# Feed-forward head: last columns turned between the first halves of two hidden tiles, residual squares and factor moved behind the second relu

**Profiler page.** How to read it: one execution, slowest core, us unless ns; L and a number is a source line. 1 busy time by engine, 2 the same in 40 slices (tenths; PEclk the granted TensorE clock), 3 DMA queues, 4 the chain that set the end, 5 groups by cost and what they waited for, 6 DMA issues and landing times.

```text
span 681.4 us, 10906 instructions; the slowest of 8 cores (677.5 to 681.4 us)
## 1 busy us (share of the span) xinstructions
PE 657.3 (96%) x4230; PEld 575.0 (84%) x4230; DVE 493.0 (72%) x842; ACT 322.5 (47%) x509; POOL 94.6 (14%) x73
## 2 busy tenths in 40 slices
PE   4989999999999999999999999999989999999995
PEld 4988998989899898788888867668889999999993
DVE  5589979999897888767676587759666555555544
ACT  5664433743743474553433243433476444444443
POOL 2224312412323105320000011000000000000001
PEclk9999999999999999999999999999999999999998
DMA  8872523324313418664454041203547655666521
GB/s 219 231 236 75 147 67 94 99 76 147 98 63 98 148 26 170 166 136 96 99 117 99 1 154 63 63 0 94 185 142 231 216 186 186 186 189 188 186 87 62
DMA packets 66483, 87.25 MB, mean 128 GB/s; under 512 B 37368, under 2 KB 46392, under 8 KB 65784
## 3 DMA queue, kind: packets, MB, share of 16 engines
q1 hardware_dynamic: 66433, 86.57, 44.2%
HBM read 72.79 MB, written 13.80 MB: 127 GB/s over the span
## 4 chain that ended last, share of the span: by engine, by line
PE 88%; DVE 5%; DMA 3%; ACT 3%; issue 1%; SPq 1%; DVEq 0%; ACTq 0%
PE psum L245 30%; PE psum L1991 28%; PE psum L1653 5%; PE psum L1667 5%; PE psum L1374 4%; PE psum L1342 2%; PE psum L1344 2%; PE psum L1297 2%; DMA p_raw_rest<-w_kv 2%; PE psum L1289 2%; PE psum L1298 2%; PE psum L750 1%; PE psum L745 1%; DMA k_latt<-w_q 1%; PE psum L1348 1%
## 5 line engine op out<-in xcount | busy, mean ns | idle before, releaser
L245 PE MATMUL psum<-k_work_hi,p_wk_hi 128*128 128x256 f32 (+1 forms) x384 | 110.7, 288 | 2.4 <-DVE p_wk_lo L527 1.8
L245 PE MATMUL psum<-k_work_hi,p_wk_lo 128*128 128x256 f32 (+1 forms) x384 | 107.7, 280 | 0.0
L245 PE MATMUL psum<-k_work_lo,p_wk_hi 128*128 128x256 f32 (+1 forms) x384 | 107.6, 280 | 0.0
L1874 DVE TENSOR_TENSOR c_w_lo<-k_w_raw,c_w_hi 128x1024 fp32r<-128x1024 f32 x48 | 58.5, 1221 | 31.8 <-ACT c_w_hi L1792 31.8
L245 PEld LDWEIGHTS psum<-k_work_hi,p_wk_hi 128*128 128x128 f32 (+1 forms) x384 | 69.2, 180 | 4.5 <-DVE p_wk_lo L527 2.6
L245 PEld LDWEIGHTS psum<-k_work_lo,p_wk_hi 128*128 128x128 f32 (+1 forms) x384 | 69.3, 180 | 0.5
L245 PEld LDWEIGHTS psum<-k_work_hi,p_wk_lo 128*128 128x128 f32 (+1 forms) x384 | 69.3, 180 | 0.0
L245 PE MATMUL psum<-k_value_hi,k_work_hi 128*128 128x512 f32 x128 | 51.2, 400 | 0.0
L1991 PE MATMUL psum<-k_work_hi,c_w_hi 128*128 128x256 f32 x176 | 49.4, 281 | 1.5 <-ACT c_relu L1804 1.0
L245 PE MATMUL psum<-k_value_hi,k_work_lo 128*128 128x512 f32 x128 | 50.6, 396 | 0.0
L1792 ACT ACTIVATE c_w_hi<-k_w_raw 128x1024 fp32r<-128x1024 f32 x48 | 49.1, 1046 | 2.6 <-DMA k_w_raw<-w_ff 1.5
(11 more groups left out here) (266 smaller groups left out, 1880.2 us busy)
## 6 DMA issues: line engine op xcount, KB each, us to landing
k_w_raw<-w_ff SPq DMA_DIRECT2D x64, 512.0 KB, 4.8
k_work_raw<-x_t SPq DMA_DIRECT2D x32, 256.0 KB, 3.5
feat<-k_latt SPq DMA_DIRECT2D x32, 256.0 KB, 2.8
v_dram<-p_raw_rest SPq DMA_DIRECT2D x16, 256.0 KB, 3.3
k_w_raw<-w_o SPq DMA_DIRECT2D x8, 512.0 KB, 5.2
p_raw_rest<-w_kv SPq DMA_DIRECT2D x5, 612.0 KB, 6.6
p_raw_rest<-w_q SPq DMA_DIRECT2D x6, 384.0 KB, 6.5
p_wk_hi<-feat SPq DMA_DIRECT2D x4, 512.0 KB
```

Of the source, the lines that this page charges most:

```text
L245: op = nc.tensor.matmul(out, w[i], a[j], start=start and k == 0, stop=stop and k == 2, skip_group_check=shared)
L1874: nc.vector.tensor_tensor(w_lo[i % RING], raw[:, i % RAW, :], w_hi[i % RING].bitcast(F32), ALU.subtract).then_inc(w_ready, 1)
```

**Timings so far.**

| what | value |
|---|---|
| time, median of 3 runs | 681.84 us (681.1 to 682.46) |
| time of the profiled execution | 683.21 us |
| its span, slowest core (core 1) | 681.4 us; all cores 677.5 to 681.4 |
| granted TensorE clock, mean by core | 0.995 to 0.998 |
| busy share PE, DVE, ACT | 96%, 72%, 47% |
| L1792 high part of a weight (ACT), mean | 1046 ns |
| L1874 low part of a weight (DVE), mean | 1221 ns |
| L1804 relu of a hidden tile (ACT), mean | 381 ns |
| PE busy in 510 to 540, 540 to 600, 600 to 670 us | 30.00 of 30, 60.00 of 60, 70.00 of 70 us |
| PE busy in 494 to 503 us | 7.22 of 9 us |

**Reference program.**

```python
    x = x + hybrid_mixer(rmsnorm(x, g_mix))        # ends with "@ w_o"
    h2 = _rmsnorm(x, g_mlp[l])
    u = jnp.einsum('bsd,df->bsf', h2, w_ff1[l])
    x = x + jnp.einsum('bsf,fd->bsd', jnp.square(jax.nn.relu(u)), w_ff2[l])
    return _rmsnorm(x, g_final)
```

**Modification.** Three moves; no operation is added or dropped. On TensorE the turning of columns 4 to 7 comes after the first half of hidden tile 0 instead of after the first halves of tiles 0 and 1. On ACT the two sums of squares of the residual rows come one after tile 1's relu and weights, one after tile 2's, instead of both ahead of tile 0's relu. On DVE the factor made from them comes after tile 4 instead of ahead of tile 0's square.

```diff
         high_weight(KC + LEAD)
-        for t in range(TT):
+        def square_rows(t):
 
             act.wait_ge(x2_done, 2 * TT)
             if t:
                 act.wait_ge(summed, t)
             nc.scalar.activation(junk[:, :], x2[:, t, :], ACT.Square, accum_out=small[:, SUM, t:t + 1]
                                  ).then_inc(summed, 1)
+
         done = KC + LEAD + 1
         for f in range(FT):
             relus(f)
             for i in range(done, min(done + 2, len(stream))):
                 high_weight(i)
             done = min(done + 2, len(stream))
+            if 1 <= f <= TT:
+                square_rows(f - 1)
...
         low_weight(KC + LEAD)
-        dve.wait_ge(summed, TT)
-
-        link(nc.vector.tensor_scalar(small[:, MEAN, :], small[:, SUM, :], 1.0 / D_MODEL, EPS, ALU.mult, ALU.add))
-        nc.vector.reciprocal(small[:, FACTOR, :], small[:, MEAN, :]).then_inc(factor_done, 1)
         done = KC + LEAD + 1
         for f in range(FT):
             squares(f)
...
             done = min(done + 2, len(stream))
+            if f == TT + 2:
+                dve.wait_ge(summed, TT)
+                link(nc.vector.tensor_scalar(small[:, MEAN, :], small[:, SUM, :], 1.0 / D_MODEL, EPS, ALU.mult, ALU.add))
+                nc.vector.reciprocal(small[:, FACTOR, :], small[:, MEAN, :]).then_inc(factor_done, 1)
...
         pe.wait_ge(act_ready, 2)
-        for f in range(LEAD):
-            hidden_in(f, 0, KC // 2)
+        hidden_in(0, 0, KC // 2)
         pe.wait_ge(act_ready, 4)
         for c in range(4, KC):
             turn(c)
+        hidden_in(1, 0, KC // 2)
         for f in range(LEAD):
             hidden_in(f, KC // 2, KC // 2)
```

**After the run.** The kernel needs nearly the same time, 0.38% less.

| | before | after |
|---|---|---|
| time, median | 682.15 us (681.1 to 682.46, 5 runs) | 679.59 us (678.68 to 695.13, 5 runs) |
| ratio, with its 95% interval | | 0.9962 (0.995 to 0.9974), that is 1.8 to 3.4 us less |
| profiled execution: time, span of its slowest core | 683.21 us, 681.4 us (core 1) | 679.82 us, 678.0 us (core 4) |
| first matmul of the first halves to first output product | 11.80 us | 9.38 us |

The table's ratio leaves out one of the five runs after, of 695.13 us, in which two cores had a mean granted clock of 0.952 instead of 0.996 and a span about 16 us longer; the other four took 678.68 to 679.82 us.

A forecast was written before the change was run, and what follows sets the result against it. TensorE was taken as the bound; the first output product, at 499.8 instead of 501.94 us, was to save 2.1 us, arriving whole at the end. Forecast 679.8 us, 8 times in 10 within 678.8 to 681.2.

The forecast's parts named there:

- TensorE sets the end behind the head: From 501.94 us on, 167.57 us of unbroken matmuls, so whatever the feed-forward head saves should reach the end.
- The loss was put at 2.4 us: Between 490.14 and 501.94 us, TensorE idle time and restarts: 11.80 us taken, 9.4 us of matmuls and transposes.
- The three waits listed: TensorE waits before the second halves (0.52 us), hidden tile 2 (0.97 us) and the first output product (0.30 us).
- Earlier turning: Turning columns 4 to 7 earlier on TensorE lets 1.4 us of matmuls cover the split of the turned chunks.
- about 0.1 us for x2 not ready: Price of turning earlier: transposes come at about 491.6 us, x2 is ready only at 491.63, about 0.1 us wait.
- a full 1.0 us for the transposes: TensorE's 8 transposes in the head, put at about 1.0 us of the 9.4 us of work.
- Squares off the relu's way: On ACT, tile 0's relu no longer behind the squares; hidden tile 2 starts unhindered near 496.9, ends near 499.7 us.
- The first output product: On TensorE, end of the head: can start near 499.8 us instead of 501.94, 2.1 us earlier.
- the start of the second halves and with it the relu: Second halves on TensorE forecast near 494.1 us, tile 0's relu on ACT near 495.8 us.
- The chain from the relu to the finished low part: Relu, square, split and weight split, about 3.9 us in a row from 495.8, ahead of the first output product.
- The strongest way to slower: Squares between relus delay next hidden activation and weights, about 1.3 us twice against 2.1 saved: about 682.4 us; slower 0.04.
- The factor on DVE: The factor made from the sums of squares; claimed to be needed only at the end, no size given.

**Why the prediction was right.**

Main cause: before the change TensorE, which had work for 9.38 us between the first halves and the first output product, took 11.80 us for it, because ACT and DVE were late for it three times: 0.52 us for the split of the chunks just turned, 0.97 us for the relu of hidden tile 0 that stood behind two squares on ACT, and 0.30 us for the low part made from that relu. The early turn and the moved squares made them early enough. With both, the kernel went from 682.15 to 679.59 us, and the traces show 2.4 us of it in that stretch and 0.1 behind it.

- **TensorE sets the end behind the head, so a saving there arrives whole.** It held: from the first output product to the end of the matmuls it was 167.66 us before and 167.56 after. The 0.1 us is the late start of the output product itself: after an idle wait its first matmul took 0.33 us to the next one's start, in an unbroken stream 0.23.
- **The loss was put at 2.4 us: 11.8 us taken, less 9.4 of work.** The measured work is 9.38 us. The three waits listed add up to only 1.79 us. The rest is not listed as idle: TensorE counts as busy for 10.01 us before and 9.38 after, for the same instructions. A 256-column matmul lasts 0.28 us in the records, but the next starts 0.12 us behind it, so each stop uncovers some 0.16 us of the last one's end, about 0.5 us for the three. Some 0.15 us are left; slower restarts are part of them (behind the longest stop the second matmul started 0.20 us after the first, and not 0.12), the rest is not traced to a place.
- **Earlier turning was to cover the split and cost about 0.1 us for x2 not ready.** With this move alone the kernel took 680.37 us against 681.57 (the kernel before, run again 25 times beside the experiments), and the stretch 10.48 us instead of 11.80. The second group of eight transposes takes 0.96 us in the chain after, the first group, which waits for nothing, 0.87. So the price is about 0.1 us, as forecast, but the forecast added it to a full 1.0 us for the transposes, which take 0.9 us from the first of them to the next matmul.
- **Squares off the relu's way were to free hidden tile 2.** With squares and factor moved alone the kernel took 680.4 us against 681.57, and the stretch 10.39 us. The gains in the stretch, 1.32 and 1.41 us alone, add up to 2.73 and are 2.42 together: each starts the relu of tile 0 earlier, and once TensorE's own work sets the pace more is worth nothing. One of the squares could even have stayed: with it back ahead of the relu the stretch was 9.37 us.
- **The first output product was to start near 499.8 us, on the scale of the trace before, 2.1 us earlier.** On that scale it started at 490.14 + 9.38 = 499.52 us, 2.4 us earlier. What was sized too late is the start of the second halves and with it the relu: 494.1 and 495.8 were forecast, 490.14 + 3.78 = 493.92 and 490.14 + 5.38 = 495.52 measured. The chain from the relu to the finished low part was forecast at 3.9 us, to be what the output product waits for; it took 3.83 and was done 0.17 us before TensorE had finished hidden tile 2, so TensorE's own work set that start.
- **The time was forecast at 679.8 us, and 679.59 was measured.** That it came within 0.2 us is in part luck. The saving was some 2.5 us and not 2.1, but it was taken off 681.84 us, the median of three runs before, where five runs have 682.15: the two errors partly cancel.
- **The strongest way to slower, squares holding up the next hidden tiles, did not occur.** ACT's idle time ahead of tile 2's split fell from the 1.88 us seen at tile 1 to 0.84, and TensorE never waited. Between other operations a square took 1.04 us of ACT's time (502.06 to the relu at 503.10), not the 1.3 of the forecast: the relu starts while the sum is still being read. The Trainium skill, page "ScalarE: Activation LUTs", section "Table sets: the hidden batching unit", says that functions run from table sets that are loaded as a whole, with cheap ones such as relu and copy in every set, so squares between relus could have cost loads if Square needed another set. The trace agrees that they share one: no load stands between them, and the relu at 503.10 starts 0.09 us after the start of the accumulator read at 503.01. The one load after the head, ahead of the square root at the very end, took 1.28 us in the trace.
- **The factor on DVE** was never in the way: moved alone, it left 681.77 us against 681.57 and the stretch at 11.80 us.

**What to carry to other kernels.**

Measure a stage from its first to its last dependable event on the bounding engine and subtract the work at its unbroken step; that gave 2.4 us here, where the idle column showed 1.8. Small statistics that are needed only at the end (here two 1.1 us squares and a factor) should not stand between a producer and the first relu of a pipeline; one fitted into the slack for nothing, the second cost 1.1 us. And two moves that feed the same chain do not add: price the chain again after each.

**What the runs showed of the hardware that was not expected.**

A short wait can be missing from the brackets. In the kernel with squares and factor moved alone, TensorE lost 0.28 us ahead of the output product (0.40 us from start to start instead of 0.12) and the timeline marks no wait there: the recorded end of the matmul before covers 0.16 us of it, and the 0.12 us left are idle but unmarked. The Trainium skill, page "TensorE: Matmul & The Clock Gate", section "Step-by-step: what each phase is for", says why part of a stop stays hidden: the drain of one matmul overlaps the fill of the next, so a stream's step is shorter than a single matmul. The trace agrees, with a step of 0.12 us against a length of 0.28.
